# Seventeen extra identity products on TensorE in the four waits of a routing stage

## The edit

A new local function issues products of the identity with the first 512 columns of a finished block of the normed rows (`resid`, float32), into bank 5 of PSUM. No one reads that bank before it is written anew. Five such products stand ahead of each of three waits, and two ahead of the fourth. The added wait on `ln_freed` asks that VectorE has read bank 5 for the last time.

```diff
@@ -1210,6 +1210,13 @@
             route(3)
 
 
+            def stay_busy(n):
+
+                for _ in range(n):
+                    pe.matmul(ps[:, 5, :], ident[:], resid[:, 0, 0:512], start=True, stop=True)
+
+            pe.wait_ge(S["ln_freed"], 3)
+            stay_busy(5)
             pe.wait_ge(S["routed_hot"], 1)
             for b in range(TB):
                 for prev in range(b):
@@ -1251,8 +1259,10 @@
                                        ident[:])
                 ins.then_inc(up, 1)
 
+            stay_busy(5)
             pe.wait_ge(S["gathered"], 16)
             turn(rows_in, S["rows_up"])
+            stay_busy(2)
             pe.wait_ge(S["xT_ready"], 1)
             for j in range(GU_PIECES):
                 gate_up(j + 1, j)
```

## What the kernel has to compute

```python
probs = jax.nn.softmax((h @ w_router).astype(jnp.float32), axis=-1)
sel = probs + b_router
group_score = lax.top_k(sel.reshape(T, N_GROUPS, EXPERTS_PER_GROUP), TOP_K)[0].sum(-1)
best_group = jnp.argmax(group_score, axis=-1)
in_group = (jnp.arange(N_EXPERTS) // EXPERTS_PER_GROUP)[None, :] == best_group[:, None]
_, expert_idx = lax.top_k(jnp.where(in_group, sel, -jnp.inf), TOP_K)
...
xs = h[row_tok].reshape(n_blocks, EXPERT_BLOCK, D)
def expert_block(args):
    xb, e = args
    return (jax.nn.silu(xb @ w_gate[e]) * (xb @ w_up[e])) @ w_down[e]
```

## Where the time went without the edit

| what | before |
|---|---|
| time, median of 3 runs (lowest to highest) | 1067.88 us (1066.86 to 1069.93) |
| the profiled execution: its time, and its span | 1066.51 us, 1064.8 us |
| TensorE busy; chain that ended last, share of L972 | 967.6 us (91%); 67% |
| ScalarE's split of the weight pieces (L870), idle before it | 158.2 us, 157.3 of it for L972 |
| end of the last `route` products (L1198) | 402.5 us |
| first gate/up product | 428.0 us |
| granted clock, 388 to 394 us / 394 to 397 us | 0.99 / 0.50 |
| granted clock, 397 to 430 us / 434 to 450 us | 0.50 / 1.00 |
| TensorE's next longer wait | 2.7 us, up to 455.3 us |
| granted clock, 454 to 455 us / 456 to 458 us / 459 to 460 us | 1.00 / 0.50 / 1.00 |
| VectorE takes up the index products (L1711) | 418.41 us; its work before ends at 418.26 us |

### Its profile

The page is one execution under the profiler, slowest core; times in us unless marked ns, Lnnn a source line. Parts: engine busy times, 40 slices in busy tenths (PEclk is TensorE's granted clock), DMA queues, the critical chain, the costliest instruction groups (busy, mean ns, idle before and its releaser), DMA issues.

```text
span 1064.8 us, 12955 instructions
## 1 busy us (share of the span) xinstructions
PE 967.6 (91%) x4512; PEld 782.1 (73%) x4520; DVE 849.2 (80%) x742; ACT 578.9 (54%) x480; POOL 144.1 (14%) x168
## 2 busy tenths in 40 slices
PE   2598999999889992989999999999999999999975
PEld 2467888876666882778888888888888888888752
DVE  4689734468996557789998999999899999899866
ACT  0432222247665131477777777777777777777700
POOL 2310220031222351000000000000000000000012
PEclk9699999999999985899999999999999999999988
DMA  9898953165434424989999999999999999999625
GB/s 346 329 367 315 385 165 104 67 238 159 130 89 161 159 98 136 380 307 366 412 392 392 381 401 383 392 381 379 401 391 392 391 401 391 389 383 399 254 80 197
DMA packets 91260, 316.20 MB, mean 297 GB/s; under 512 B 7392, under 2 KB 7488, under 8 KB 91232
## 3 DMA queue, kind: packets, MB, share of 16 engines
q1 hardware_dynamic: 80144, 280.54, 70.2%
q0 software_dynamic: 7392, 25.80, 6.9%
q10 hardware_dynamic: 3696, 9.48, 2.2%
HBM read 290.08 MB, written 25.72 MB: 297 GB/s over the span
## 4 chain that ended last, share of the span: by engine, by line
PE 75%; DVE 14%; DMA 4%; issue 3%; ACT 2%; POOL 1%; SPq 1%; DVEq 0%; POOLq 0%; ACTq 0%
PE ps L972 67%; PE ps L1250 3%; DVE RG_f L1342 2%; DMA RAW_f<-in_w_mod_dram 2%; DVE RE_f32r L1472 2%; DVE RAW_f L1468 1%; PE ps L1198 1%; DVE RE_f32r L1473 1%; PE ps L986 1%; PE ps L956 1%; DVE nmax L1478 1%; DVE SPLIT_f32r L1352 1%; PE ps L1054 1%; PE ps L1076 1%; DMA RAW_f<-in_w_in_dram 1%
## 5 line engine op out<-in xcount | busy, mean ns | idle before, releaser
L972 PE MATMUL ps<-SPLIT_f32r,RE_f32r 128*128 128x512 f32 x2576 | 613.2, 393 | 8.2 <-DVE RE_f32r L1737 8.2
L972 PEld LDWEIGHTS ps<-SPLIT_f32r,RE_f32r 128*128 128x128 f32 x2576 | 484.2, 189 | 108.5 <-issue 6.0
L1718 DVE TENSOR_TENSOR SPLIT_f32r<-RAW_f,SPLIT_f32r 128x2048 fp32r<-128x2048 f32 x204 | 464.2, 2289 | 50.7 <-ACT SPLIT_f32r L870 47.3
L870 ACT ACTIVATE SPLIT_f32r<-RAW_f 128x2048 fp32r<-128x2048 f32 x204 | 391.3, 1920 | 158.2 <-PE ps L972 157.3
L972 PE MATMUL ps<-RA_f32r,SPLIT_f32r 128*128 128x512 f32 x320 | 103.6, 402 | 7.2 <-DVE RQ_f L1377 3.7
L972 PEld LDWEIGHTS ps<-RA_f32r,SPLIT_f32r 128*128 128x128 f32 x320 | 62.0, 194 | 21.9 <-ACT RQ_f L705 4.0
L638 POOL COPY row_now<-row_idx 128x1 int32 (+1 forms) x17 | 7.8, 461 | 480.9 <-PE ps L1250 480.9
L697 ACT ACTIVATE SPLIT_f32r<-RAW_f 128x2048 fp32r<-128x2048 f32 x14 | 26.6, 1910 | 82.5 <-DMA RAW_f<-in_w_in_dram 53.6
L972 PE MATMUL ps<-RE_f32r,SPLIT_f32r 128*128 128x512 f32 x160 | 63.9, 399 | 0.0
L1342 DVE SCALAR_TENSOR_TENSOR RG_f<-RAW_f,cond,RG_f 128x1024 f32<-128x1024 f32 x42 | 53.9, 1283 | 5.3 <-DMA RAW_f<-in_w_mod_dram 2.9
L1352 DVE TENSOR_TENSOR SPLIT_f32r<-RAW_f,SPLIT_f32r 128x2048 fp32r<-128x2048 f32 x12 | 27.5, 2290 | 27.8 <-ACT SPLIT_f32r L697 26.8
(11 more groups left out here) (244 smaller groups left out, 892.8 us busy)
## 6 DMA issues: line engine op xcount, KB each, us to landing
RAW_f<-in_w_gate_dram SPq DMA_DIRECT2D x68, 1024.0 KB, 7.3
RAW_f<-in_w_up_dram SPq DMA_DIRECT2D x68, 1024.0 KB, 7.5
RAW_f<-in_w_down_dram SPq DMA_DIRECT2D x68, 1024.0 KB, 7.1
RAW_f<-in_w_mod_dram SPq DMA_DIRECT2D x24, 1024.0 KB, 9.6
RAW_f<-in_w_in_dram SPq DMA_DIRECT2D x14, 1024.0 KB, 7.8
RQ_f32r<-qk_rows SPq DMA_DIRECT2D x40, 256.0 KB, 4.0
expert_rows<-RA_f ACTq DMA_DIRECT2D x18, 512.0 KB, 6.8
qk_rows<-RQ_f32r POOLq DMA_DIRECT2D x32, 256.0 KB, 5.9
```

Of the source, the lines that this page charges most:

```text
L870: act.activation(split_piece(n0 % SPLIT_SLOTS, 0), raw_piece(n0 % RAW_SLOTS), ACT.Copy).then_inc(S["split_h"], 1)
L972: ins = pe.matmul(out, lhs[a], rhs[b], start=first and n == 0, stop=last and n == 2)
L1718: dve.tensor_tensor(split_piece(n0 % SPLIT_SLOTS, 1), raw_piece(n0 % RAW_SLOTS), as_f32(split_piece(n0 % SPLIT_SLOTS, 0)), ALU.subtract).t ...
```

## Timing with the edit

Change in run time: -0.42%.

With the seventeen products the kernel takes 1063.35 us (median of 6 runs, 1062.76 to 1064.40) against 1068.09 us before (6 runs). The ratio is 0.9958, 95% interval 0.9945 to 0.9970: 0.42% faster, between 0.30% and 0.55%. The ratios in this text are taken over all runs and differ a little from the quotient of two medians, which is 0.9956 here. The profiled execution has a span of 1061.1 us against 1064.8 us, and a mean granted clock of 0.972 against 0.962. TensorE is busier (982.9 us for 967.6 us) and the kernel is shorter, so busy time alone says nothing here.

What follows compares the result with a forecast made beforehand. The prediction took a serial routing chain, then TensorE, to bound the kernel. Transposes (0.9 us), gate/up products (1.7) and index products (0.1) summed to 2.7 to 2.8 us saved; it predicted 1065.0 us, range 1061.5 to 1067.6 us.

Steps and rivals of the forecast that it cites:

- What bounds the kernel: Behind the routing chain TensorE bounds the kernel, with 67% of the chain of waits, so time won there reaches the end.
- The added work fits into the waits: TensorE's four routing waits: first five products end at 408.6 to 409.5 us, later sets fit at full clock, nothing pushed back.
- The gain at the first place: Transposes at 423.67 us save 0.9 us, gate/up products from 428.0 us 1.7, index products 0.1: 2.7 to 2.8 us.
- The later wait: Wait of 2.7 us at 452.6 us: may fall otherwise, an upside of up to 2.5 us more, outside the sum.
- The way to a slower kernel: Clock stays at 1.2 GHz among added products: five take 8.8 us, overrun about 9 us, kernel 1077 us; slower 0.08.

## Review

### Why the prediction held, and which step of it missed

**The main cause.** The kernel is 4.7 us faster (1068.09 to 1063.35 us) because TensorE runs at 2.4 GHz instead of 1.2 GHz in two places of the chain that sets the end: over the first transposes and gate/up products behind the gather (0.87 + 1.59 = 2.5 us in the traces), and again behind a wait of 2.7 us about 26 us later (1.36 us). With seventeen products at the same places, but 16 columns wide, the kernel took 1068.38 us, and the clock stayed at 0.50 up to the gate/up products. With two wide products in the later wait alone it gained 1.33 us in the trace. The Trainium skill, "TensorE: Matmul & The Clock Gate", section "What's actually happening", says that "the default state is throttled, and activity releases the throttle". The traces agree for wide products: 0.50 in the old waits, 1.00 at the first gate/up product once they are filled.

**What bounds the kernel: right.** The forecast was that time won on TensorE behind the gather reaches the end. From the end of the second block of 96 products to the last down products the two traces need 535.52 and 535.51 us, so each microsecond won early is still there.

**The added work fits into the waits: right in its outcome, by less than thought.** The first five products were put at an end of 408.6 to 409.5 us, on a rise of the clock 3.5 to 5 us after their start. They ended at 409.8 us, because it rose after 5.3 us. In the kernel with two further products in the later wait it rose only after 6.1 us; there the five took 7.56 us and ended 0.04 us before the ranks, which were not later for it. The third set of five was put at 4.4 us, at full clock. It took 6.2 us, because the clock fell once more at 418.2 us, after 1.41 us of idling and the eight 24-column products that make the indices, and rose at 421.6 us. It ended 0.23 us before the gathered rows came. The kernel with two further products in the later wait had no such fall in its trace and took 4.54 us for the set. Starting a set at full clock does not promise that it stays there.

**The gain at the first place: right.** Forecast were 2.7 to 2.8 us (0.9 for the transposes, 1.7 for the gate/up products, 0.1 for the indices). The traces show 2.5 us: 0.87 and 1.59 us, and nothing for the indices. VectorE took these up 19.49 us after the last router products had begun, and 19.48 us before the change; the 0.04 us won ahead of the transposes have another source, which was not looked for.

**The later wait: the step that was mis-weighed and mis-sized.** The forecast said that the clock may not fall in the wait of 2.7 us about 26 us later, as an upside of up to 2.5 us beside a sum that held nothing of it. It came in the trace of the changed kernel. Two products put into that wait on top of the change brought nothing more (ratio to before 0.9961, against 0.9958), and the mean clocks of the changed kernel's six runs (0.972 or 0.974) are those of the runs with this wait filled (0.972 to 0.975), so it belongs to the likely case. That it would come was a possibility in the forecast and not reasoned out, and why the clock holds there is still open. Its size is 1.36 us: the clock was at 0.50 from 455.4 to 458.8 us before, 3.4 us at half rate, which can cost at most 1.7 us. No working is given for the 2.5 us; 1.7 us and the 0.8 us by which the transposes were slower would make it up, but these transposes lie inside the stretch and would be counted twice. With the kernel before and two products in this wait alone the saving was 1.33 us in the trace and 1.6 us in the times (ratio 0.9985, 0.9975 to 0.9996). With 1.36 us added to 2.5 us the traces explain 3.9 us; the measured interval is 3.2 to 5.9 us. The point forecast of 1065.0 us was 1.65 us high, mostly for the lack of this term, and the range of 1061.5 to 1067.6 us held the time. A gain within 0.3% had been held a little likelier (0.48) than the one beyond 0.3% that came (0.44).

**The way to a slower kernel: did not occur as told.** The fear was a clock that stays at 1.2 GHz among the added products, with 8.8 us for each five and 1077 us for the kernel. The clock rose in all five traces that had wide products in the routing stage. A small form of it was seen: with only the last seven products and two in the later wait, the clock rose only after 424 us, the five products took 7.23 us, and the transposes came 1.36 us later than before.

**Which products matter.** With the first ten alone the kernel takes 1067.65 us (ratio 0.9999): the clock they raise is lost again in the wait of 6.4 us for the gather. With the last seven alone it takes 1064.86 us, 0.26% faster. All seventeen give 0.42%. The two intervals overlap (0.9963 to 0.9985, 0.9945 to 0.9970), and the traces behind the gather hardly differ. About half of the difference lies in runs of the seven with a lower mean clock (4 of 11, 1065.8 to 1067.0 us): the other seven runs average 1064.3 us, 0.35% below before. Whether the clock fell at the later wait in those, or rose too late in the set, stays open. With the later wait filled too, none of six runs was such a one, but chance may do that with six runs. Three of the four were about 2.5 us slower than the rest, more than the 1.4 us of the later wait alone, and no trace of such a run exists.

### What to carry to other kernels

Where TensorE idles ahead of work that sets the end, look at the granted clock of the microseconds behind the wait, not at the wait: a stretch of 3.4 us at 0.50 can cost 1.7 us (1.36 us here), and a few wide products with no reader buy it back if they end before the awaited data. Put them directly ahead of the work that matters: the full clock that the first ten products gave was lost in the next wait of 6.4 us. Count a stretch at half rate once, with all that lies in it, check every later wait of some microseconds in the same way, and size each set for half rate where the wait allows it, since the clock's rise came 3.0 to 6.1 us after the start of wide products.

### What the runs showed of the hardware

- Busy records were no measure for the clock. With seventeen 16-column products TensorE was busy 8.72 of 20 us at a clock of 0.50 throughout. And before the change the clock fell at 394 us while it showed as fully busy with 16-column float32 products, 4.5 us after these had begun.
- The same wait of 2.72 us was followed by a fall to 0.50 in three traces (the kernel before, seventeen 16-column products, the first ten alone) and by none in two (all seventeen, the last seven alone), with the same instructions around it. What differs is the clock's history and the position of the wait, by 1 to 4 us. No run here separates the two. The wait stands between two sets of transposes, so that no product ran for some 5.3 us (451.54 to 456.83 us, before) and some 4.9 us (449.36 to 454.22 us, changed kernel). Whether transposes help to hold the clock, no run here shows.
- The rise is not at a fixed distance from the work. It came 3.0 us (419.2 us, last seven products), 3.5 us (428.0 us, before), 5.3 us (402.7 us, changed kernel), 5.4 us (418.7 us, last seven products with two more in the later wait) and 6.1 us (404.1 us, all seventeen with two more in the later wait) after wide products began.
